# Moving the samples' projections behind the first prompt outputs in an eight-core HGRN2 / gMLP step

## The edit

The outputs of block U now come ahead of `proj_s`; the wait for `proj_s`'s bank moves to the head of these outputs, and for the first sample head of pass 1 ahead of the call; the waits for the ninth tile of x remain only at the first sample head; in `sample_out` the wait for the cast state moves ahead of the first product.

```diff
--- before.py
+++ after.py
@@ -359,8 +359,7 @@
             def proj_s(p, h):
                 si = si_of(p, h)
                 k = sample_bank(p, h)
-                take(k, "vsV", si + 1)
-                if p == 0:
+                if p == 0 and h == 1:
                     pe.wait_ge(S["axh"], 9)
                     pe.wait_ge(S["vxh"], 9)
                 for n, kind in enumerate("zqg"):
@@ -379,8 +378,8 @@
             def sample_out(si):
                 take(5, "vsbg", si + 1)
                 pe.wait_ge(S["vsmask"], si + 1)
+                pe.wait_ge(S["gS0B"], 2 * si + 2)
                 mm(bank(5, 64), sV[0:64, :], sSc[0:64, :], True, False)
-                pe.wait_ge(S["gS0B"], 2 * si + 2)
                 for i in range(16):
                     ins = mm(bank(5, 4, 128, i * 4), S0B[:, i * 128:(i + 1) * 128], sA[:, i * 4:(i + 1) * 4], False, True)
                 ins.then_inc(S["psbo"], 1)
@@ -420,6 +419,8 @@
             def outputs(U):
                 b, gi = U % 2, U // 2
                 k = 5 if b else 7
+                if b == 0 and is_sample(gi // H, gi % H + 1):
+                    take(sample_bank(gi // H, gi % H + 1), "vsV", si_of(gi // H, gi % H + 1) + 1)
                 take(k, "vbg", U + 1)
                 for n in range(4):
                     mm(bank(k, 128, 128, n * 128), VT[b][:, n * 128:(n + 1) * 128], SCO[b][:, n, :], n == 0, False)
@@ -552,9 +553,9 @@
                     sample_keys(si)
                 keys_values(U + 1)
                 proj("g", p, k, 1)
+                outputs(U)
                 if is_sample(p, k):
                     proj_s(p, k)
-                outputs(U)
                 proj_v(p, k, 0, 0, 2)
                 outputs(U + 1)
                 proj_v(p, k, 0, 2, 4)
@@ -674,6 +675,7 @@
                         proj("g", 1, 0, 0)
                     if p == 0 and n == 6:
                         proj("g", 1, 0, 1)
+                        take(sample_bank(1, 0), "vsV", si_of(1, 0) + 1)
                         proj_s(1, 0)
                         proj_v(1, 0, 0)
                 if p == 0:
```

## The computation

```python
proj = x @ w_in                      # q, f_logit, i_in (v), gate; 2048 wide each
q = silu(q); log_f = log(lb + (1-lb)*sigmoid(f_logit)); v = i_in
# per chunk and head
q_dec = q*exp(cum); k_inv = k*exp(-cum); k_end = k*exp(cum_last-cum)
scores = where(causal, q_dec @ k_inv.T, 0)
o      = scores @ v + q_dec @ s
s      = exp(cum_last)[:, None]*s + k_end.T @ v
o = rmsnorm(o)*gnorm * silu(gate);  x <- LayerNorm(ALPHA*x + o @ w_out)
# hgrn2_branch is called for the prompts and for the samples with the same weights
```

## Baseline

| | before |
|---|---|
| median of 3 runs | 1243.63 us (1232.68 to 1425.09) |
| profiled execution, its own time | 1236.58 us |
| its span, slowest core (6) | 1235.5 us; cores 1222.2 to 1235.5 |
| granted TensorE clock by core | 0.995 to 0.999 |
| TensorE busy | 1195.9 us, 97% |
| VectorE, ScalarE, GpSimd busy | 846.0, 733.9, 649.0 us (68, 59, 53%) |
| chain that ended last | TensorE 81%, DMA 7%, VectorE 5%, ScalarE 2%, GpSimd 2% |

### One profiled run, no edit

One profiled execution on the slowest core, in us unless ns is written; L12 is line 12 of the kernel. 1 busy time (PEld: TensorE's weight loads), 2 busy tenths in 40 slices (PEclk: granted clock), 3 DMA queues, 4 the chain that ended last, 5 costly groups with the idle time before them and its releaser, 6 DMA issues.

```text
span 1235.5 us, 25041 instructions; the slowest of 8 cores (1222.2 to 1235.5 us)
## 1 busy us (share of the span) xinstructions
PE 1195.9 (97%) x8880; PEld 656.5 (53%) x8880; DVE 846.0 (68%) x1474; ACT 733.9 (59%) x1404; POOL 649.0 (53%) x789
## 2 busy tenths in 40 slices
PE   4999999999899999999999999999999999999997
PEld 2656665666444445444465666666644444554443
DVE  3488887777595268636577777877769515875487
ACT  3679888888423366531368888888842435763300
POOL 5276676677512546662036677667760255567500
PEclk9999999999999999999999999999999999999999
DMA  9387877877948930399446777888685694008512
GB/s 209 52 149 146 166 150 148 171 161 131 209 143 103 166 71 2 59 152 182 119 112 140 142 160 132 169 171 184 149 177 131 115 160 79 1 1 133 107 68 77
DMA packets 103784, 157.39 MB, mean 127 GB/s; under 512 B 66544, under 2 KB 68592, under 8 KB 103664
## 3 DMA queue, kind: packets, MB, share of 16 engines
q0 software_dynamic: 27504, 95.58, 42.6%
q1 hardware_dynamic: 76160, 60.21, 21.2%
HBM read 192.73 MB, written 27.00 MB: 178 GB/s over the span
## 4 chain that ended last, share of the span: by engine, by line
PE 81%; DMA 7%; DVE 5%; ACT 2%; issue 2%; POOL 2%; SPq 0%; DVEq 0%; ACTq 0%; POOLq 0%
PE PS L305 81%; DMA ARENA<-xp 2%; DMA ARENA<-ARENA 2%; DMA XT<-ARENA 1%; DVE ARENA L1147 1%; DVE ARENA L1144 1%; DVE ARENA L1157 1%; ACT L685 1%; POOL ARENA L1478 1%; DMA WH<-wia 1%; DMA ARENA<-s 1%; DMA WBIG<-woa 1%; ACT ARENA L761 0%; DVE ARENA L1032 0%; DVE ARENA L1160 0%
## 5 line engine op out<-in xcount | busy, mean ns | idle before, releaser
L305 PE MATMUL PS<-XT,WH 128*128 128x512 bf16 x2560 | 588.9, 380 | 5.9 <-ACT ARENA L815 2.2
L305 PEld LDWEIGHTS PS<-XT,WH 128*128 128x128 bf16 x2560 | 243.1, 98 | 275.9 <-issue 12.0
L305 PE MATMUL PS<-WBIG,OT 128*128 128x512 bf16 x1024 | 228.2, 381 | 4.6 <-DMA WBIG<-woa 2.3
L305 PEld LDWEIGHTS PS<-WBIG,OT 128*128 128x128 bf16 x1024 | 99.1, 98 | 123.2 <-issue 8.6
L685 ACT ACT_TABLE_LOAD x108 | 138.6, 1283 | 2.9 <-PEq L141 1.1
L1167 DVE SCALAR_TENSOR_TENSOR ARENA<-ARENA,PS 128x512 f32<-128x512 f32 (+1 forms) x80 | 46.6, 591 | 128.8 <-ACT ARENA L816 128.8
L305 PE MATMUL PS<-WH,XT 128*128 128x128 bf16 x2048 | 129.7, 219 | 0.6 <-issue 0.6
L305 PEld LDWEIGHTS PS<-WH,XT 128*128 128x128 bf16 x2048 | 119.6, 98 | 4.8 <-issue 0.7
L1478 POOL TENSOR_TENSOR ARENA<-ARENA,GB 128x512 bf16<-128x512 f32 (+1 forms) x68 | 86.6, 1302 | 66.0 <-DVE ARENA L1194 66.0
L305 PE MATMUL PS<-WBIG,XT 128*128 128x512 bf16 x512 | 112.8, 379 | 0.0
L1429 POOL TENSOR_TENSOR ARENA<-ARENA 128x4 f32<-128x4 f32 x64 | 39.2, 613 | 134.2 <-DVE ARENA L1032 134.2
(11 more groups left out here) (163 smaller groups left out, 1897.6 us busy)
## 6 DMA issues: line engine op xcount, KB each, us to landing
WH<-wia POOLq DMA_DIRECT2D x64, 512.0 KB, 8.9
ARENA<-s SPq DMA_DIRECT2D x32, 512.0 KB, 6.2
sso<-ARENA POOLq DMA_DIRECT2D x32, 512.0 KB, 5.9
WH<-wuz POOLq DMA_DIRECT2D x32, 512.0 KB, 9.2
ARENA<-xp SPq DMA_DIRECT2D x24, 512.0 KB, 6.1
WBIG<-woa POOLq DMA_DIRECT2D x32, 256.0 KB, 5.3
WBIG<-wv POOLq DMA_DIRECT2D x16, 512.0 KB, 12.0
WBIG<-wob POOLq DMA_DIRECT2D x16, 512.0 KB, 8.5
```

What stands on the lines that cost most here:

```text
L305: return pe.matmul(out, lhsT=lhsT, rhs=rhs, start=start, stop=stop, skip_group_check=True)
```

## Measured

Run time stayed within half a per cent, up by 0.43%.

| | before | after |
|---|---|---|
| median of all runs | 1235.70 us (20 runs) | 1241.02 us (20 runs, 1238.24 to 1244.43) |
| ratio of undisturbed runs | | 1.0043, 95% interval 1.0034 to 1.0052 |
| profiled execution, its span | 1236.58, 1235.5 us | 1242.21, 1241.2 us |
| granted TensorE clock by core | 0.995 to 0.999 | 0.997 to 0.999 |
| TensorE busy | 1195.9 us, 97% | 1193.5 us, 96% |

What follows compares the result with a forecast made beforehand. TensorE, busy 97% of the span, was taken as the bound; 3.3 - 1.9 - 0.8 gave +0.6 us, no change that can be told. From undisturbed runs of before at 1233 to 1244 us it forecast 1240 us, range 1230 to 1251.

Steps and rivals of the forecast that it cites:

- the outputs would stand for GpSimd's state products: Outputs 1.36 us earlier wait for GpSimd's second state product, 0.55 us in six first-pass steps, not the first: 3.3 us.
- the prediction found no wait: Second pass: GpSimd's second state product ready at about 875.65, wanted by the outputs at 875.82, so no cost.
- a gap of 0.12 us between the samples' projections and the outputs: TensorE, after the 8 sample products: gap goes once outputs stand behind 512-column products, 16 times, about 1.9 us saved.
- the wait for the cast state, moved ahead of `sample_out`'s first product: TensorE, sample's first output product: moving this wait earlier saves at most about 0.05 us in each of 16, 0.8 us.
- The strongest way to a slower end: GpSimd's lateness paid in full in both passes, some 1.2 us in 15 steps, 18 us; kernel about 1257 us.

## Afterwards

### Why the prediction was wrong

The prediction said 1240 us and a sum of +0.6 us, no change that can be told. Measured: 1241.02 us and 0.43% slower (0.34 to 0.52%), 5.3 us. That the two times lie 1.0 us apart is luck: 1240 less 0.6 takes the kernel before to be at 1239.4 us, its median is 1235.70, and this error of 3.7 us hides most of the 4.7 us that the sum misses.

**The step that failed** is a term that the prediction put at nothing without a reason: it moved the samples' projections later on TensorE and never asked what their later end costs. That term is the **main cause**. The samples' projections now stand behind the first prompt outputs and end 0.44 us later in their step. ScalarE reads them before it may load its table and square the prompt outputs, since its order is fixed. So the squares, VectorE's gated product behind them (the outputs times the gate) and all that follows come 0.44 us later. TensorE had about 0.05 us of slack to that chain at most (0.44 us of delay cost 0.39 to 0.43), at the samples' sum of squares, whose PSUM bank the gated product frees: the next head's z projection starts 0.68 us after the prompt's second sum of squares (sumsq) in place of 0.24 to 0.29. This is 0.39 to 0.43 us in 14 steps, 5.7 us. Three runs show it. With the order alone put back the kernel takes 1.0004 of before (0.9995 to 1.0013); with the order changed and one square moved ahead of the samples' activations on ScalarE, 1.0011 (1.0002 to 1.0020); with the order of before and five small activations added on ScalarE, 0.39 us, 1.0057 (1.0037 to 1.0077).

**That the outputs would stand for GpSimd's state products, 0.55 us in six steps of the first pass, 3.3 us, and not in its first step with samples:** this failed too, in both halves. It took one step of one core for the rule. There GpSimd started its four products 0.14 us ahead of the end of the g projection; in five of the six other steps of pass 0 behind the first on that core it is 2.0 us ahead or more, as it is in six of seven on core 0 and in all seven on core 4. After the change the median stretch from the g to the v projection is 1.75 us against 1.76. The first step, which the prediction took out, is the one that waits. On that same core (6) of before GpSimd started there 0.07 us behind the place that the outputs were moved to:

```profile
53.20 0.86 PE L305 MATMUL PS<-XTS,WH 128*128 128x64 bf16 x24
53.27 2.15 POOL L1414 TENSOR_TENSOR ARENA<-ARENA 128x128 bf16<-128x128 f32 x4
```

After the change this step's stretch is 0.27 to 1.06 us longer on all eight cores. It is no fixed cost: in the kernel with the square moved, which has the same order, it waited on four cores, and in the one with the samples' sum of squares later on none. For the second pass the prediction found no wait, from starts 0.84 us ahead; the median bears it out (1.82 and 1.82), its first step with samples does not (0.14 to 1.03 us on four cores). In all these stretches are about 1.1 us per core longer, not 3.3, and mostly in other steps than forecast.

**That a gap of 0.12 us between the samples' projections and the outputs would go, 1.9 us:** the gap is real but the wait did not make it. With the outputs gone from behind them, the 8 sample products still need 0.57 us until the next product starts. Nothing was gained. (The change reorders 15 steps, so 16 was one too many for this term.)

**That the wait for the cast state, moved ahead of `sample_out`'s first product, would bring up to 0.8 us:** it has the other sign. The stretch from the second sumsq to the next z projection rose from 0.86 to 0.95 us in pass 0 and to 0.89 in pass 1, and stayed there with the order put back, 0.9 us in all. The overall time can't resolve it.

**The strongest way to a slower end** was GpSimd's lateness paid in both passes, 18 us. The direction was right; the engine was mostly another, ScalarE, and GpSimd's part was 1.1 us. The three costs, 5.7, 1.1 and 0.9 us, make 7.7 us by the timelines, more than the measured 4.2 to 6.4; the surplus is open.

What the prediction left out can be read in the profile of before. It asked which inputs the earlier work, the outputs, would find not ready. It did not ask who reads the later work, the samples' projections, and what that reader has behind it. ScalarE is busy 59% of the span, which hides that its table load of 1.28 us, two squares and an activation of 0.81 us between them stand in one row between those projections and a bank that TensorE takes within 0.3 us of its release.

A move of the blocked product did not help: with the samples' sum of squares four products later its stall went, but the scores (0.2 us) and the second outputs (0.48 us) of the next step waited instead, the scores on the late chain, the outputs on GpSimd products that took 3.16 us in place of 2.23 beside a product of VectorE. The kernel took 1.0060 of before (1.0045 to 1.0074). Its interval and that of the plain change overlap, so whether it is slower still was not settled.

The Trainium skill, "ScalarE: Activation LUTs", section "What ACT_TABLE_LOAD costs", has 1283 ns for a table load and some 1380 ns of drain beside it. The first agrees with the 1283 ns mean of the profile. The second is not seen in this chain: in a step after the change the load starts 0.01 us after the last activation's end at 729.90, and the square behind it starts at 731.21, 1.30 us after the load's start.

### What to carry to other kernels

When work is moved later on the engine that bounds the kernel, look up its reader and all that the reader's engine has queued behind it in fixed order, and follow that to the next thing the bounding engine waits for; the slack is the number that decides, and a busy share of 59% tells nothing of it. Taking away one wait on TensorE brought two others here, while 0.5 us taken from the late chain repaired the loss. Read a repeating step on more than one repeat and core before a row of it goes into a sum, and read its first repeat by itself: a median over the steps hid a wait that all eight cores had there.

### What the runs showed of the hardware

In the changed kernel, a product held back by a semaphore cost more than the wait (core 0, the samples' sum of squares of one step of pass 1). VectorE had freed its bank at 733.78, and its place behind the product before it was at 733.80 (733.59 and 0.216 us). But its weight load was held too: it came at 734.00, 0.22 us after VectorE's end, where it is otherwise done under the product before, and the product behind it started 0.23 us later in place of 0.07. So TensorE lost 0.39 us to a bank that was free just in time.

Twenty-four products of 64 columns take 0.79 us (33 ns each), and the switch around the eight products with 64-column weights costs 0.12 us over their pitch of 56 ns, with the outputs and their wait behind them as well as with the v projection.

VectorE's 64x1024 bf16 product takes 1.33 us as a rule, and much longer in single steps of every kernel traced: 3.65 us on one core of before, 3.75 to 4.28 on three cores of the changed one. In two such steps that were looked at (3.65 us each, one in before and one in the run with the later sum of squares) GpSimd's two casts ran beside it. In the latter the step was 0.75 us longer. The other way round, GpSimd's four state products took 3.16 us in place of 2.23 when this product started 1.36 us behind them. Why the long ones happen in some steps only was not followed up.
